# A decoder layer on eight cores: final stores of two feature rows at a time, with the output laid out for them

**Profile.** The page is one execution under the profiler, slowest core; times in us unless marked ns, Lnnn a source line. Parts: engine busy times, 40 slices in busy tenths (PEclk is TensorE's granted clock), DMA queues, the critical chain, the costliest instruction groups (busy, mean ns, idle before and its releaser), DMA issues.

```text
span 2766.0 us, 41977 instructions; the slowest of 8 cores (2761.0 to 2766.0 us)
## 1 busy us (share of the span) xinstructions
PE 2720.7 (98%) x14993; PEld 1299.3 (47%) x14993; DVE 1990.8 (72%) x2769; ACT 840.6 (30%) x1226; POOL 556.3 (20%) x579
## 2 busy tenths in 40 slices
PE   8999999999999999999999999999999999999995
PEld 3444444445666444444444444444444444444442
DVE  5866665898888645788766676666998765767767
ACT  0312222787666237333200122111333100221115
POOL 3100000231111658311100111056000000000156
PEclk9999999999999999999999999999999999999998
DMA  9964146756667759799999887888899898555835
GB/s 155 193 118 88 48 86 162 134 113 118 136 146 187 204 145 250 126 153 154 151 170 209 136 121 116 131 226 213 162 166 172 140 196 193 84 84 92 166 134 132
DMA packets 254703, 408.67 MB, mean 148 GB/s; under 512 B 92001, under 2 KB 130017, under 8 KB 253922
## 3 DMA queue, kind: packets, MB, share of 16 engines
q0 software_dynamic: 92336, 193.64, 46.9%
q1 hardware_dynamic: 145458, 176.69, 23.3%
q10 hardware_dynamic: 16704, 35.66, 4.5%
HBM read 492.28 MB, written 104.27 MB: 216 GB/s over the span
## 4 chain that ended last, share of the span: by engine, by line
PE 96%; DVE 2%; issue 1%; DMA 1%; POOL 1%; ACT 0%; DVEq 0%; ACTq 0%; POOLq 0%
PE sp L1586 58%; PE sp L1392 8%; PE sp L640 8%; PE sp L908 8%; PE sp L576 5%; PE sp L522 1%; PE sp L1100 1%; PE sp L1118 1%; PE sp L951 1%; PE sp L977 1%; PE sp L620 1%; DMA arena<-xT 1%; PE sp L661 1%; PE sp L1042 1%; PE sp L1053 0%
## 5 line engine op out<-in xcount | busy, mean ns | idle before, releaser
L1586 PE MATMUL sp<-arena 128*128 128x512 f16 x7408 | 1599.7, 379 | 0.0
L1586 PEld LDWEIGHTS sp<-arena 128*128 128x128 f16 (+1 forms) x7408 | 724.8, 98 | 875.3 <-issue 2.2
L1909 DVE TENSOR_TENSOR arena<-sp,arena 128x512 f32<-128x512 f32 (+1 forms) x348 | 236.7, 689 | 160.8 <-PE sp L1586 144.3
L1995 DVE TENSOR_TENSOR arena<-arena,sp 128x512 f32<-128x512 f32 x256 | 169.4, 684 | 141.6 <-PE sp L1586 141.0
L908 PE MATMUL sp<-arena 128*128 128x512 bf16 x1024 | 236.8, 379 | 1.8 <-DVE arena L356 1.8
L640 PE MATMUL sp<-arena 128*128 128x512 bf16 x1024 | 222.2, 379 | 0.0
L1392 PE MATMUL sp<-arena 128*128 128x512 bf16 x1024 | 221.7, 379 | 0.3 <-DVE arena L1381 0.3
L140 POOL DMA_DIRECT2D arena<-wup x88 | 66.7, 758 | 771.8 <-DVE arena L1599 461.1
L1943 ACT ACTIVATE arena<-sp 128x512 f32<-128x512 f32 x86 | 51.4, 598 | 417.8 <-PE sp L1586 417.8
L363 ACT ACTIVATE arena<-sp,arena 64x512 f32<-64x512 f32 x134 | 91.6, 684 | 267.9 <-PE sp L640 257.0
L1435 POOL TENSOR_TENSOR arena<-arena 128x512 f32<-128x512 f32 x117 | 149.9, 1281 | 114.4 <-DVE arena L1995 76.2
(11 more groups left out here) (156 smaller groups left out, 2601.2 us busy)
## 6 DMA issues: line engine op xcount, KB each, us to landing
arena<-wup POOLq DMA_DIRECT2D x88, 1024.0 KB, 12.4
arena<-wdn POOLq DMA_DIRECT2D x22, 1408.0 KB, 17.7
z2s<-arena SPq DMA_DIRECT2D x39, 512.0 KB, 12.7
arena<-wob SPq DMA_DIRECT2D x32, 512.0 KB, 6.0
arena<-xres SPq DMA_DIRECT2D x32, 512.0 KB, 7.9
x1s<-arena ACTq DMA_DIRECT2D x64, 256.0 KB, 7.2
arena<-z2s SPq DMA_DIRECT2D x29, 512.0 KB, 13.6
arena<-wdb POOLq DMA_DIRECT2D x10, 1408.0 KB, 13.0
```

Of the source, the lines that this page charges most:

```text
L1586: ins = nc.tensor.matmul(bank(k, bk), w, x, start=(first and i == 0), stop=(last and i == len(ws) - 1), skip_group_check=True)
L1909: S_.dve(lambda: nc.vector.tensor_tensor(out=o, in0=a, in1=b, op=op), [ba, bb], [bo])
L1995: S_.dve(lambda: nc.vector.tensor_tensor(out=v, in0=v, in1=o, op=op), [b, bo], [b])
```

**Timings so far.**

- time, median of 3 runs: 2768.02 us (2766.91 to 2768.33)
- the profiled execution's own time: 2767.09 us
- its span on the slowest core: 2766.0 us (all cores 2761.0 to 2766.0)
- TensorE busy: 2720.7 us, 98%
- VectorE, ScalarE, GpSimd busy: 72%, 30%, 20%
- DMA packets of 2 to 8 KB: 123,905 of 254,703
- final stores: 32 of 256 KB, issued 2717.4 to 2756.6 us

**Task.**

```python
def layer_norm(x, g, b):
    xf = x.astype(jnp.float32)
    mu = xf.mean(-1, keepdims=True)
    var = jnp.square(xf - mu).mean(-1, keepdims=True)
    return ((xf - mu) * lax.rsqrt(var + LN_EPS) * g + b).astype(x.dtype)

def swiglu(x, w_up, w_down):
    gate, up = jnp.split(jnp.einsum('bsd,df->bsf', x, w_up), 2, axis=-1)
    return jnp.einsum('bsf,fd->bsd', jax.nn.silu(gate) * up, w_down)

def reference(x, ...):
    for i in range(DEPTH):      # DEPTH = 1, x is (1, 16384, 2048) float32
        mix = token_mixer(x, ...)
        x = layer_norm(ALPHA * x + mix, ln1_g[i], ln1_b[i])
        x = layer_norm(ALPHA * x + swiglu(x, w_up[i], w_down[i]), ln2_g[i], ln2_b[i])
    return x
```

**Change tried.** The output tensor in memory becomes `[quarter, pair of rows, 128, 2, 512]`: for one partition the two rows of a pair lie side by side, 4 KB, and the 128 partitions follow each other. In the last pass the two rows of a pair and half take neighbouring places in SBUF, and one 512 KB store takes both once the second is finished. The places of the two halves of one row are then no longer neighbours, so the residual loads of this pass come as two of 256 KB for each row instead of one of 512 KB. `lead`, the number of rows whose subtraction goes ahead of the first multiplication, goes from 3 to 4. The strip before keeps its single stores, at new addresses. The host undoes the layout.

```diff
-    k.outT_d = dt("outT", [KC, 128, TOK], F32, kind="ExternalOutput").ap()
+    k.outT_d = dt("outT", [4, KC // 2, 128, 2, 512], F32, kind="ExternalOutput").ap()
...
-    def last_pairs(st, ss, pair_q, zr, load_xq, acc, bhl):
+    def last_pairs(st, ss, pair_q, zr, zoff, load_xq, acc, bhl):
+        half = {}
...
-            c0 = st * TS + hh * 512
-            final.append(S_.dma("sp", k.outT_d[n, :, c0:c0 + 512], z, [bz], [Buf("out%d_%d_%d" % (st, n, hh))], "of", group=outs))
+            p = n // 2
+            half[hh, p] = half.get((hh, p), 0) + 1
+            if half[hh, p] == 2:
+                v = view(k, zoff[2 * p, hh], 1024, F32).rearrange("p (a b) -> p a b", a=2)
+                final.append(S_.dma("sp", k.outT_d[2 * st + hh, p], v, [zr[2 * p, hh][1], zr[2 * p + 1, hh][1]],
+                                    [Buf("out%d_%d_%d" % (st, p, hh))], "of", group=outs))
...
-        lead = 3
+        lead = 4
...
-            zr = {}
+            zr, zoff = {}, {}
...
-                    o = zslots[2 * n:2 * n + 2] if last else ring(n)
+                    o = [zslots[4 * p + 2 * e + n % 2] for e in range(2)] if last else ring(n)
+                    for e in range(2):
+                        zoff[n, e] = o[e]
...
-                        final.append(S_.dma("act", k.outT_d[n, :, c0:c0 + 512], z, [bz], [b], "of%d" % (idx % 6)))
+                        final.append(S_.dma("act", k.outT_d[2 * st + hh, n // 2, :, n % 2, :], z, [bz], [b], "of%d" % (idx % 6)))
...
-        oT = res.results[c]["outT"]
+        oT = res.results[c]["outT"].transpose(1, 3, 2, 0, 4)
```

More of the change, by code:

```diff
@@ L2098, in phase3 @@
                 if last:
-                    last_pairs(st, ss, pair_q, zr, load_xq, acc, bh)
+                    last_pairs(st, ss, pair_q, zr, zoff, load_xq, acc, bh)
                 else:
```

**Effect.** Change in run time: -0.21%.

The kernel after takes 2762.43 us (median) beside 2768.33 us before in the same comparison: ratio 0.9979, interval [0.9972, 0.9986], some 5.9 us saved. The forecast was 2765.8 us with a range down to 2762.6, so the direction was right and the saving nearly three times the forecast 2 us. In some executions a whole die runs slowed by the chip, whatever the kernel; all ratios and all medians from here on leave those executions out, and without them the two medians are 2762.01 and 2767.95 us.

A forecast was written before the change was run, and what follows sets the result against it. The prediction took the drain of the last stores to set the end: 0.7 us (earlier issue) + 2 (backlog) - 0.7 (pair stores' price), about 2 us saved of 2768, giving 2765.8 us, range 2762.6 to 2768.6.

The forecast's parts named there:

- The place of the gain: End of the last pass: stores, not TensorE, set the end, with 9.4 us of draining after the last store is issued.
- backlog term: Final stores: if engines at 159 and 255 GB/s run nearer to 300, 1 to 3 us go, 2 in the sum.
- bound: Kernel end: about 4 us behind 2756, some 6 us saved; chance of below 2762.5 us put at 0.13.
- The reason given for it: Final stores: the change halves the number of pieces and makes each 512 KB run contiguous in memory.
- The 0.7 us from the shorter ScalarE tail: Behind GpSimd's last tile: one ScalarE scaling after row 15 instead of two, so the last store is issued 0.7 us earlier.
- The price of the pair stores: Final stores: up to 1.3 us waiting for the second row, about 1 us longer last drain; 0.7 us in the sum.
- The risk named for the other side: Last pass: residual loads land late, VectorE holds PSUM banks, TensorE stands some 7 us, 2773 us; chance of slower 0.06.

**Why the prediction was wrong in size.**

**The main cause.** Before the change a final store wrote 128 pieces of 2 KB at a stride of 8 KB in memory, on all eight cores at about the same time, and at that stride each piece held a DMA engine for 137 ns on the slowest core instead of 88. With the rows in memory padded from 8 to 10 KB and nothing else changed, the kernel took 2761.31 us beside 2766.57, ratio 0.9982 [0.9972, 0.9992], and a 256 KB store of the last stretch landed in 2.1 us instead of 7.1 (median, slowest core of each). With the single stores written as dense runs of 256 KB it took 2761.29 us beside 2767.36, ratio 0.9976 [0.9966, 0.9986]. The whole change took 2762.01 us beside 2767.95, ratio 0.9979 [0.9972, 0.9986]. So taking away the stride is enough, by itself, for a gain as large as the whole one, within the intervals.

The end of each kernel on its eight cores, in us: mean from the end of the last matrix product to the issue of the last store, then mean (and range) from that issue to the end, in one profiled execution of each.

| kernel | to the last issue | from it to the end | median time |
|---|---|---|---|
| before | 18.4 | 7.6 (5.5 to 9.4) | 2767.95 |
| order of the last operations alone | 17.7 | 8.4 (7.3 to 9.8) | 2766.68 |
| layout of the change alone | 18.4 | 4.0 (2.3 to 5.0) | 2763.24, 2763.62 (two executions) |
| rows padded to 10 KB | 18.4 | 2.4 (2.3 to 2.5) | 2761.31 |
| single stores, dense runs | 18.4 | 2.4 (2.3 to 2.6) | 2761.29 |
| pair stores, dense 2 KB pieces | 17.3 | 4.8 (4.3 to 5.2) | 2762.11 |
| the whole change | 17.3 | 4.2 (3.8 to 4.8) | 2762.01 |

**The place of the gain was right.** The prediction said that the end is set by the drain of the stores: 9.4 us from the last issue to the end, with the engines counted as wholly busy and yet moving 159 and 255 GB/s. It is there that most of the time went: 4.8 us of drain after, on the slowest core, at 297 and 382 GB/s in the same stretches.

**The step that failed is the size of the backlog term**, the time won because the DMA engines no longer fall behind. It was put at 1 to 3 us, with 2 in the sum. Measured alone, with nothing but the stride taken away, it was 5.3 us (padded rows) and 6.1 us (dense runs). The profile before said more: engines that are busy without a break at 159 GB/s and later reach 338 GB/s with pieces of the same size are being held up. Even at the 300 GB/s that the prediction named, the 4.72 MB of the last 18 stores, first issued at 2743.8 us, would be through at about 2759.5 us (an estimate from these numbers), while the kernel ended at 2766.0; that points to a term near 5 us and not 2. The prediction gave as its bound "an end about 4 us behind 2756, some 6 us saved", and then a small chance to it. It was close to what came, 5.9 us.

**The reason given for it was not the one that acts.** The prediction named fewer pieces and a contiguous run together, without asking which. Fewer pieces are worth little: the pair stores in dense pieces of 2 KB kept the gain (ratio 0.9981 [0.9970, 0.9992]), and each 2 KB took 82 ns of an engine in pieces of 4 KB and 88 to 89 ns in dense or padded pieces of 2 KB, against 137 ns before. Fewer stores are not needed either, as the dense single ones show. The layout of the change with the single stores left as they were took 2763.24 and 2763.62 us in two executions, some 3 us less than the 2766.57 of before beside it. What joining the rows adds to that is not in the drain, which is as long on average (4.0 us beside 4.2), but in the last issue, 1.1 us sooner.

**The 0.7 us from the shorter ScalarE tail came at the issue.** With the order of the last operations changed alone, the last store was issued 17.7 us after the last product instead of 18.4. The kernel then took 2766.68 us, ratio 0.9998 [0.9987, 1.0008], no gain that can be told from none: the stores already queued took 7.1 us each (median, slowest core) to land, and the drain grew from 7.6 to 8.4 us. In the whole change the last issue is 1.1 us sooner by the same count. On its slowest core the last scaling still ends at 2756.12 us, as before, but only because that core began its last GpSimd work 0.7 us later, a difference between cores and executions. Where the further 0.4 us comes from was not looked into.

**The price of the pair stores was somewhat higher than put.** The prediction had up to 1.3 us for the wait for the second row and about 1 us for the larger last transfer, and set 0.7 us in the sum without saying how it got there. The drain behind the last issue is 4.2 us on average in the whole change and 2.4 with single stores well placed, and the ranges over the cores don't meet: 1.8 us longer. With its last issue 1.1 us sooner, the whole change is left some 0.7 us behind the dense single stores, and that is the difference of the medians (2762.01 and 2761.29); the intervals of the ratios overlap, so the times alone do not prove it. The wait for the second row does not show as a later last issue.

**The risk named for the other side did not appear.** Twice as many residual loads were to come late and stop TensorE for some 7 us. At half the size they landed in 14.8 us (median) instead of 23.8, and TensorE stayed busy through every stretch from 2560 to 2650 us.

The Trainium skill bears on the cause. Its page "DMA: Bandwidth & Descriptors" (section "Latency and other measured facts") reports that copies between tensors in HBM slow down when the row pitch from partition to partition is a large power of two, from 512 KiB on, and advises padding the pitch by a few KiB or laying tiles out contiguously. It calls its explanation by memory channels an inference. The runs here agree with both remedies, 2 KB of padding (2761.31 us) and dense runs (2761.29 us), and show the loss at a pitch of only 8 KB, far below those on the page. At a pitch of 16 KB with pieces of 4 KB they show none (2761.95 us), so the pitch alone does not decide.

**What stays open.** Pieces of 4 KB at a stride of 16 KB, which leave as much memory untouched as before, cost nothing that shows (2761.95 us, ratio 0.9981 [0.9972, 0.9991]); I had expected most of the gain to go. Whether 2 KB at 16 KB or 4 KB at 8 KB would be slow was not run. Nor were well placed single stores together with the new order of the last operations, which by the table above should beat the whole change. Nor was the slow pattern run on one core alone, so how much of it is owed to eight cores writing the same pattern at the same time is not known. That the pieces meet on the same part of the memory is an inference; shown is the dependence on the stride.

**What to carry to other kernels.**

When DMA engines are counted as busy without a break but move half of what they move elsewhere with pieces of the same size, look at the addresses in memory before the size of the pieces: pad the row or lay each tile out as one run. Padding is a change of one shape, and here it won as much, within the intervals, as a change that also paired rows, moved buffers and split loads. It pays only where stores are what the kernel waits for, as behind the last computation; check that first by the time from the last issue to the end.

**What the runs showed of the hardware.**

- A store of 256 KB as 128 pieces of 2 KB, with all eight cores storing, had a median landing of 7.1 us at a stride of 8 KB (4.3 to 7.1 over the cores), 3.7 us at 4 KB (2.4 to 4.2; core 2 in both), and 2.1 us at 10 KB or as a dense run (2.1 to 2.3). In DMA time a piece took 137 ns at the stride of 8 KB on the slowest core (115 on core 1, the fastest) and 88 ns at 10 KB. Pieces of 4 KB at a stride of 16 KB took 164 to 176 ns over the cores, beside 164 when dense.
- With good placement all eight cores wrote at once faster than the 300 GB/s that the prediction had counted on: in the kernel after, 382 GB/s from 2751 to 2755 us and 408 GB/s from 2757 to 2759 on core 7. From 2751 to 2755 us the other seven moved 347 (core 2) to 375 GB/s. The Trainium skill, page "HBM Reference" (section "Specifications (TRN2)"), gives about 358 GB/s as each core's share when both cores of a pair stream; these short stretches of stores lie above it on seven of the eight cores.
